# Rearranging the tail of a forgetting-attention layer: last logits, output products and gate products

## The edit

The last pair's logits are issued directly behind the weighing of the pair before, and the four Y products that stood ahead of them come later. The two first E products, which stood ahead of the last two Y products, come behind all of Y, with the others. The eight idle matmuls (`keep_up`: 4 calls on float32 operands) go. The second bank of Y is scaled in two quarters behind the first splits of x1 and no longer inside the post norm. The loads and splits of the tail are put in another order and partly in other places, p is loaded early to a place of its own, and one unit's remainder (G 0, 2) is made by VectorE and no longer by GpSimd. Cut to its core:

```diff
@@ -48,7 +48,6 @@
 FIRST_COLS, LATER_COLS = slice(0, CHUNK_W[0]), slice(CHUNK_W[0], 2 * CHUNK_W[0])
 FIRST_PARTS = (slice(0, 2 * P), slice(2 * P, 4 * P), slice(4 * P, T))
 WARM_UP = 13
-KEEP_UP = 4
 HALVED = (1, 2)
 X_PIECES = [(k, part) for k in range(1, KT)
             for part in ((slice(0, HALF), slice(HALF, T)) if k in HALVED else (slice(0, T),))]
@@ -81,8 +80,8 @@
     ("E", 1, 0): ("xqt", 1), ("Y", 0, 0): ("spare", 2), ("K", 6, 0): ("B", "ends"), ("Y", 1, 0): ("v0", 0),
     ("Y", 0, 1): ("v4", 1), ("K", 7, 0): ("A", "ends"), ("Y", 1, 1): ("v_8", 2), ("Y", 0, 2): ("B", 0), ("Y", 1, 2): ("x0", 1),
     ("Y", 0, 3): ("x4", "ends"), ("Y", 1, 3): ("x1", 2), ("E", 0, 0): ("x5", 0), ("G", 0, 0): ("x2", 1),
-    ("G", 0, 1): ("x6", "ends"), ("G", 0, 2): ("x3", 2), ("G", 0, 3): ("x7", 0), ("G", 1, 0): ("A", 1),
-    ("G", 1, 1): ("kt0", "ends"), ("G", 1, 2): ("spare", 2), ("G", 1, 3): ("v4", "rstd")}
+    ("G", 0, 1): ("x6", "ends"), ("G", 0, 2): ("x3", 2), ("G", 0, 3): ("x7", 0), ("G", 1, 0): ("A", "rstd"),
+    ("G", 1, 1): ("kt0", "mids"), ("G", 1, 2): ("spare", 1), ("G", 1, 3): ("v4", "ends")}
 SPLIT_AT += [FROM_K[u][0] for u in UNITS[FIRST_K:]]
 RAW_AT = [u % 3 if u < FIRST_Q else (0, 1, 2, "lp", "cb")[(u - FIRST_Q) % 5] if u < FIRST_K else FROM_K[UNITS[u]][1]
           for u in range(len(UNITS))]
@@ -96,7 +95,7 @@
 
 
 LO_DVE = [(kind == "V" and n < 2) or (u < FIRST_K and kind in "QZK" and u % 3 != 0)
-          or (kind, n) == ("G", 1) for u, (kind, n, i) in enumerate(UNITS)]
+          or (kind, n) == ("G", 1) or (kind, n, i) == ("G", 0, 2) for u, (kind, n, i) in enumerate(UNITS)]
 
 
 def valid(kt):
@@ -126,7 +125,7 @@
 TB, OB = 4, 6
 OZ_AT = 3 * P
 Q_BANK, Z_BANK = (2, 4), (5, 6)
-Y_BANK, E_BANK, G_BANK, X1_BANK = (7, 3), (0, 1), (2, 4, 6), (6, 5, 7, 3)
+Y_BANK, E_BANK, G_BANK, X1_BANK = (7, 3), (0, 1), (2, 4, 6), (5, 6, 7, 3)
 
 
 FINISH = (slice(0, HALF), slice(HALF, HALF + HALF // 2), slice(HALF + HALF // 2, D))
@@ -185,7 +184,7 @@
     out += [("mask", 0)]
     fill(KT)
     out += [("group", "Z", 1, k) for k in range(KT)] + [("z_gate", 1)]
-    out += [("v_split", 0)]
+    out += [("v_split", 0), ("p_load",)]
     fill(LEAD)
     for pr in range(PAIRS - 1):
         h0, h1 = 2 * pr, 2 * pr + 1
@@ -203,6 +202,7 @@
             split(("Y", 1, 2))
             out += [("mask", pr + 1)]
             load(("G", 0, 0))
+            out += [("xq_load",)]
         fill(3)
         out += [("turn", pr, 0), ("turn_split", pr, 0)]
         fill(1)
@@ -221,48 +221,44 @@
         fill(4)
 
     split(("Y", 0, 3))
-    load(("G", 0, 1))
     fill(6)
     out += [("k_drains",), ("weigh", h0), ("v_split", h1 + 1), ("weigh", h1), ("gate", pr)]
-    split(("Y", 1, 3), ("E", 0, 0))
-    load(("G", 0, 2), ("G", 0, 3))
-    fill(4)
+    load(("G", 1, 0), ("G", 0, 1))
+    split(("Y", 1, 3))
 
     pr, h0, h1 = PAIRS - 1, HEADS - 2, HEADS - 1
-    out += [("logits", pr), ("v_split", h1), ("late_load",), ("reduce", pr)]
-    split(("G", 0, 0))
-    load(("G", 1, 0), ("G", 1, 3))
-    out += [("exp", pr)]
+    out += [("logits", pr), ("v_split", h1)]
+    split(("E", 0, 0))
+    load(("G", 0, 2))
+    out += [("g_load",), ("reduce", pr)]
     fill(1)
-    out += [("gate_turn", pr - 1), ("gate_split", pr - 1)]
-    split(("G", 0, 1))
-    load(("G", 1, 1))
-    fill(3)
+    out += [("gate_turn", pr - 1), ("gate_split", pr - 1), ("exp", pr)]
+    fill(2)
     out += [("turn", pr, 0), ("turn_split", pr, 0)]
     fill(1)
     out += [("turn", pr, 1), ("turn_split", pr, 1)]
     fill(1)
-    out += [("turn", pr, 2), ("turn_split", pr, 2), ("p_split",), ("root_table",)]
-    split(("G", 0, 2))
-    load(("G", 1, 2))
-    split(("G", 0, 3))
-    fill(3)
+    out += [("turn", pr, 2), ("turn_split", pr, 2)]
+    load(("G", 1, 1), ("G", 0, 3))
+    split(("G", 0, 0))
+    out += [("p_split",)]
+    split(("G", 0, 1))
+    out += [("root_table",)]
+    fill(2)
     out += [("weigh", h0), ("weigh", h1), ("gate", pr)]
-    fill(1)
-    out += [("fill", "E", 0, 0, 0), ("gate_turn", pr), ("gate_split", pr), ("fill", "E", 0, 1, 0)]
+    load(("G", 1, 2), ("G", 1, 3))
     fill(2)
-    out += [("post_norm",)] + [("fill", "E", 0, h, 1) for h in range(2)] + [("gate_bias", 0), ("gate_bias", 1), ("keep_up",)]
-    out += [("x1_sum", 0), ("x1_turn", 0), ("x1_sum", 1), ("x1_turn", 1)]
-    for q in range(QUARTERS):
-        out += [("x1_split", q)]
-        if q == 0:
-            out += [("gate_bias", 2)]
-        if q + 2 < QUARTERS:
-            out += [("x1_sum", q + 2)]
-        split(*(("G", 1, i) for i in ((), (0, 1), (2,), (3,))[q]))
-        out += [("group", "G", 0, 2 * q + k) for k in range(2)]
-        if q + 2 < QUARTERS:
-            out += [("x1_turn", q + 2)]
+    out += [("hi", UNIT["G", 0, 2]), ("gate_turn", pr), ("gate_split", pr), ("lo", UNIT["G", 0, 2])]
+    split(("G", 0, 3), ("G", 1, 0))
+    out += [("hi", UNIT["G", 1, 1])]
+    fill(7)
+    out += [("post_norm",), ("fill", "E", 0, 0, 0), ("fill", "E", 0, 1, 0), ("fill", "E", 0, 0, 1), ("gate_bias", 0)]
+    out += [("x1_sum", 0), ("x1_turn", 0), ("fill", "E", 0, 1, 1), ("x1_sum", 1), ("x1_turn", 1), ("gate_bias", 1)]
+    out += [("x1_split", 0), ("x1_split", 1)] + [("group", "G", 0, k) for k in range(2)]
+    out += [("y_scale", 2), ("x1_sum", 2), ("hi", UNIT["G", 1, 2]), ("x1_turn", 2), ("y_scale", 3), ("x1_sum", 3)]
+    out += [("x1_split", 2), ("lo", UNIT["G", 1, 1])] + [("group", "G", 0, k) for k in range(2, 4)] + [("gate_bias", 2)]
+    out += [("hi", UNIT["G", 1, 3]), ("x1_turn", 3), ("x1_split", 3), ("lo", UNIT["G", 1, 2]), ("lo", UNIT["G", 1, 3])]
+    out += [("group", "G", 0, k) for k in range(4, KT)]
     out += [("sigmoid_table",), ("finish", 0)]
     for part in (1, 2):
         out += [("group", "G", part, k) for k in range(KT)] + [("finish", part)]
@@ -334,6 +330,7 @@
                         "pt": pt[:].rearrange("p a n -> p (a n)")[:, 0:2 * D].rearrange("p (h n) -> p h n", h=2)}
         raw_place = {0: wraw[:, 0], 1: wraw[:, 1], 2: wraw[:, 2], "lp": lp[:, T:2 * T], "cb": cb[:, T:2 * T], "rstd": rstd_b[:]}
         raw_place["ends"] = lpcb[:].rearrange("p (a n) -> p a n", a=2)[:, :, T + HALF:2 * T]
+        raw_place["mids"] = lpcb[:].rearrange("p (a n) -> p a n", a=2)[:, :, T:T + HALF]
 
         g_pre_sb, fl = x_head[:, 0:KT], x_head[:, KT:KT + P].rearrange("p (t n) -> p t n", t=TT)
 
@@ -375,7 +372,7 @@
         xq_raw, xq_first, q_nat = sz, rstd_b, lp[:, 0:T]
         early_cb, late_cb = cb[:, 0:T].rearrange("p (h n) -> p h n", h=2), cb[:, T:T + HALF]
         early_lp, late_lp = lp[:, 0:T].rearrange("p (h n) -> p h n", h=2), lp[:, T:T + HALF]
-        p_raw, p_sp = v[:, 4, D - PLE:D], kt_[:, 1, :, 0:PLE].rearrange("p s (k n) -> p s k n", k=PK)
+        p_raw, p_sp = x_head[:, KT:KT + PLE], kt_[:, 1, :, 0:PLE].rearrange("p s (k n) -> p s k n", k=PK)
         x1, yg, work = lp[:, 0:T], cb[:, 0:T], v[:, 0:2, 0:HALF]
         xq_last = mask_sb
         g_post_b = v[:, 0:4, D - 2 * P:D]
@@ -425,6 +422,10 @@
 
             return ps[:, LS, 0:LATE_W] if r == 2 else ps[:, TB + r, 0:EARLY_W]
 
+        def x1_place(n):
+
+            return ps[:, X1_BANK[n], 0:2 * P]
+
         def probs_part(s, r):
 
             return pt[:, s, 2 * EARLY_W:PROBS_W] if r == 2 else pt[:, s, r * EARLY_W:(r + 1) * EARLY_W]
@@ -460,6 +461,8 @@
                     sp.wait_ge(gate_dve, 6)
                 elif RAW_AT[u] == "rstd":
                     sp.wait_ge(k_whole, 2 * PAIRS)
+                elif RAW_AT[u] == "mids":
+                    sp.wait_ge(turned, 3 * PAIRS)
                 elif RAW_AT[u] == "ends":
                     for raw in ("lp", "cb"):
                         sp.wait_ge(*lo_done(max(w for w in range(FIRST_K) if RAW_AT[w] == raw)))
@@ -527,13 +530,16 @@
                     load_bias(a[0])
                 if what == "load":
                     load_unit(a[0])
-                if what == "late_load":
-                    sp.wait_ge(vs_lo, HEADS)
+                if what == "p_load":
+                    sp.wait_ge(fl_turned, 1)
                     sp.dma_start(p_raw.rearrange("p (k n) -> p k n", k=PK), p_t).then_inc(p_in, 16)
-                    sp.dma_start(g_post_b, g_post.rearrange("o (a n) -> o a n", a=4).to_broadcast([P, 4, 2 * P])).then_inc(g_post_in, 16)
+                if what == "xq_load":
                     sp.wait_ge(early_masked, PAIRS)
                     sp.wait_ge(late_masked, PAIRS)
                     sp.dma_start(xq_last[:], xq).then_inc(xq_last_in, 16)
+                if what == "g_load":
+                    sp.wait_ge(vs_lo, HEADS)
+                    sp.dma_start(g_post_b, g_post.rearrange("o (a n) -> o a n", a=4).to_broadcast([P, 4, 2 * P])).then_inc(g_post_in, 16)
             for n, part in enumerate(FINISH):
                 sp.wait_ge(g_add, n + 1)
                 sp.dma_start(out[:, part], yg[:, part]).then_inc(out_done, 16)
@@ -759,19 +765,16 @@
                 elif what == "gate_bias":
                     n = a[0]
```

(22 more changed lines are left out.)

## What the kernel has to compute

```python
def layer(x, p):                                   # x (1024, 1024), p (1024, 256), float32
    h = rmsnorm(x, ln_pre)
    q, k, v, z, fl = split(h @ w_in)               # 16 heads of 64
    cum = cumsum(log_sigmoid(fl + b_f))
    s = q @ k.T / 8 + cum[t] - cum[s]              # causal, per head
    o = softmax(s) @ v
    y = (o * silu(z)) @ w_out                      # "Y", the output products
    x = x + rmsnorm(y, ln_post)                    # "x1"
    gate = sigmoid(x @ w_gate + b_gate)            # "G", the gate products
    return x + (p @ w_ple) * gate                  # "E", the embedding products
```

## Baseline

| | before |
|---|---|
| time, median of three | 297.53 us |
| span of the profiled execution, slowest core | 291.1 us |
| spans of the eight cores | 288.5 to 291.1 us |
| TensorE busy | 283.2 us (97%) |
| VectorE, ScalarE, GpSimd busy | 139.4, 146.4, 127.3 us |
| granted TensorE clock in the tail | 1.00 in each stretch of 5 us from 240 us on |

### Profiler output for the unedited kernel

The page is one execution under the profiler, slowest core; times in us unless marked ns, Lnnn a source line. Parts: engine busy times, 40 slices in busy tenths (PEclk is TensorE's granted clock), DMA queues, the critical chain, the costliest instruction groups (busy, mean ns, idle before and its releaser), DMA issues.

```text
span 291.1 us, 4343 instructions; the slowest of 8 cores (288.5 to 291.1 us)
## 1 busy us (share of the span) xinstructions
PE 283.2 (97%) x1684; PEld 247.9 (85%) x1684; DVE 139.4 (48%) x274; ACT 146.4 (50%) x225; POOL 127.3 (44%) x78
## 2 busy tenths in 40 slices
PE   8989999999999999899999999999999999999894
PEld 8889999999999988788787878888787878877684
DVE  2565337114920374772635364373535454552782
ACT  4566696135311475846634334374544527655561
POOL 3000004820301133607855554649597865996300
PEclk9999999999999999999999999999999999999999
DMA  7999992372056259791421505052283707369601
GB/s 165 298 313 338 335 323 65 79 261 80 0 154 215 74 154 284 244 243 50 101 82 36 217 16 167 3 177 75 52 274 103 224 0 189 123 173 214 226 1 72
DMA packets 17444, 45.13 MB, mean 155 GB/s; under 512 B 2288, under 2 KB 3712, under 8 KB 17424
## 3 DMA queue, kind: packets, MB, share of 16 engines
q1 hardware_dynamic: 16688, 44.32, 49.9%
q10 hardware_dynamic: 432, 0.53, 0.9%
q0 software_dynamic: 304, 0.02, 0.2%
HBM read 44.25 MB, written 0.60 MB: 154 GB/s over the span
## 4 chain that ended last, share of the span: by engine, by line
PE 78%; DMA 7%; POOL 6%; ACT 3%; DVE 2%; SPq 1%; issue 1%; DVEq 0%; ACTq 0%
PE ps L678 37%; PE ps L616 29%; PE ps L750 4%; DMA v<-x_t 3%; DMA wraw<-w_units 2%; PE ps L716 2%; DMA v<-p_t 2%; PE ps L707 2%; POOL xh L549 2%; POOL xl L549 2%; PE ps L730 2%; PE ps L736 1%; POOL vs L549 1%; POOL lpcb L577 1%; POOL vs L581 1%; DVE vs L952 1%
## 5 line engine op out<-in xcount | busy, mean ns | idle before, releaser
L678 PE MATMUL ps<-xh,wsp 128*128 128x512 f32 x224 | 81.1, 413 | 0.0
L678 PEld LDWEIGHTS ps<-xh,wsp 128*128 128x128 f32 x224 | 42.2, 188 | 11.0 <-issue 2.5
L616 PE MATMUL ps<-wsp,xh 128*128 128x336 f32 (+2 forms) x192 | 45.7, 322 | 1.2 <-DVE wsp L952 1.2
L678 PE MATMUL ps<-xl,wsp 128*128 128x512 f32 x112 | 44.1, 394 | 0.0
L616 PEld LDWEIGHTS ps<-wsp,xh 128*128 128x128 f32 x192 | 33.2, 188 | 1.7 <-DVE wsp L952 1.5
L616 PE MATMUL ps<-wsp,xl 128*128 128x336 f32 (+2 forms) x96 | 30.8, 321 | 0.0
L914 ACT ACTIVATE lpcb<-lpcb,nmax 128x512 f32<-128x512 f32 x16 | 11.2, 725 | 26.1 <-DVE nmax L1102 26.1
L678 PEld LDWEIGHTS ps<-xl,wsp 128*128 128x128 f32 x112 | 21.3, 190 | 2.9
L581 POOL TENSOR_TENSOR vs<-v,vs 128x512 fp32r<-128x512 f32 x16 | 19.0, 1194 | 8.0 <-ACT vs L909 7.9
L577 POOL TENSOR_TENSOR lpcb<-lpcb,mask_sb 128x1024 f32<-128x1024 f32 x8 | 19.2, 2395 | 7.5 <-DMA lpcb<-scratch 7.5
L1071 DVE TENSOR_TENSOR ps<-ps,rstd_b 128x512 f32<-128x512 f32 x14 | 9.7, 696 | 26.1 <-PE ps L678 26.1
(11 more groups left out here) (199 smaller groups left out, 607.9 us busy)
## 6 DMA issues: line engine op xcount, KB each, us to landing
wraw<-w_units SPq DMA_DIRECT2D x29, 512.0 KB, 6.3
lpcb<-w_units SPq DMA_DIRECT2D x12, 512.0 KB, 6.4
lpcb<-x_n SPq DMA_DIRECT2D x8, 512.0 KB, 9.3
lpcb<-scratch SPq DMA_DIRECT2D x8, 512.0 KB, 5.6
v<-x_t SPq DMA_DIRECT2D x5, 512.0 KB, 12.0
lpcb<-scratch SPq DMA_DIRECT2D x16, 128.0 KB, 3.0
wraw<-w_units SPq DMA_DIRECT2D x4, 384.0 KB, 6.6
wraw<-w_units SPq DMA_DIRECT2D x4, 320.0 KB, 8.2
```

Of the source, the lines that this page charges most:

```text
L616: m = mm(ps[:, t, 0:w], (xh, xl)[S_HALF[e]][:, k, t * P:(t + 1) * P], w_cols(u, M_HALF[e], slice(k % 2 * w, (k % 2 + 1) * w)), start=(k == ...
L678: i = mm(into, lhs, rhs, start=(first and e == 0 and kind != "G"), stop=(last and e == MMS - 1))
```

## Measured

Slower: a run takes 1.7% more time than it did.

The changed kernel took 303.57 us (median of 4, 303.12 to 304.18) against 297.58 us for the kernel before in the same comparison: a ratio of 1.0167, with a 95% interval of 1.0122 to 1.0211 (the quotient of the two medians, 1.020, lies within it). It is slower, where about 2 us less had been forecast; whether by over 2% is not clear. Ratios, and the time of the changed kernel's second measurement further down, leave out executions in which cores of one die ran at a lower granted clock and which took over 5% longer.

The account below looks back on a forecast made before the run. TensorE was taken to bound the tail, with its granted clock 1.00 throughout. Gains of 1.1 + 0.26 + 0.81, less 0.1, about 2.1 us, gave 295.3 us, range 294.4 to 297.2 us.

Parts of the forecast that it names:

- the wait for loads: In the tail: logits some 2.8 us earlier without a wait, later quarters just in time; no load wait in the sum.
- the strongest way to the other side: Gate splits ahead of the post norm's squares: one landing 3 us late delays squares, x1 and gate products; 298.5 us.
- 1.1 us for the idle matmuls: In TensorE's tail, 272.31 to 273.47 us: the idle products go off the path, a gain of about 1.1 us.
- 0.26 and 0.81 us for two stops: TensorE's tail stops for the last gated heads (0.26 us) and the first quarter of x1 (0.81 us) should both go.
- The small new stop: Between the last transpose and the weighing, with only two products there instead of three: a cost of 0.1 to 0.2 us.

Follow-up runs that it names:

- the changed kernel's second measurement: The changed kernel, unaltered, timed again beside the kernel before on another chip: 297.59 us, ratio 1.0173.

## Review

### Why the prediction was wrong

- **Main cause.** The change puts ScalarE's splits of three gate weight units ahead of the post norm's squares. The first of them waits for a load that lands late: 4.75 us of waiting on the slowest core of the first profile, 5.37 us on that of a second execution on another chip. ScalarE takes its work in the order of the program, so the squares, x1 and its transposes wait behind a split whose product is needed only later. With these three splits and their remainders moved behind the first x1 splits (and those of two further units, already behind, a little further back), all loads untouched, the kernel took 0.993 of the time before (291.27 against 293.39 us), where the change as it is takes 1.0167 to 1.0173.

- **The size of it.** Against that repaired order, the changed kernel's slowest core on the second chip began its squares 4.3 us later (12.60 against 8.28 us behind the last weighing), its x1 transposes 4.85 us later (16.49 against 11.64), and its last gate group 7.85 us later (33.53 against 25.68). Of the first 4.85 us, 4.3 us are the wait for the load and 0.5 us stand between squares and transposes. The other 3.0 us are TensorE's clock: it stopped for 4.80 us, the granted clock was 0.50 behind the stop, and the stretch from the transposes to the last group took 17.04 us, against 14.04 us in the repaired order and 13.41 us on a core of the same execution whose clock held. With idle matmuls over the stop the clock stayed at 1.00 and that stretch took 13.3 to 13.4 us on all cores; the kernel then took 1.0068 of the time before.

- **A second, smaller wait.** Even where the load came soon enough for the squares, TensorE stopped for 1.2 to 1.3 us, since VectorE makes the remainder of unit (1, 0) ahead of the post norm's scaling, and was late with it: the remainder of unit (0, 2), which the change gave to VectorE, took 2.76 to 5.05 us beside GpSimd's, where one takes 1.21 us alone.

- **The step that failed** is the wait for loads, which the forecast put at nothing: it counted 2.1 us of gains and no wait on a transfer. It named the mechanism as the strongest way to the other side ("if one landed 3 us late, the squares, x1 and all gate products would wait", 298.5 us, or 298.4 us by its own terms), but ended its range at 297.2 us and so left that case out. The case was not a rare one. The profile page of the kernel before has the loads of such units, with their number, size and median time from issue to landing:

```profile
wraw<-w_units SPq DMA_DIRECT2D x29, 512.0 KB, 6.3
```

The kernel before issued the load of unit (0, 3) at least 8.7 us ahead of its split on its slowest core (issue by 258.08 us, split at 266.82 us). In both executions of the changed kernel it was issued between 0.7 us ahead of the last weighing's start and 0.6 us behind it, and ScalarE came to the split 4.4 us behind that start. That leaves 3.8 to 5.1 us, and the shortest time from issue to split on any of the sixteen cores was 5.3 us, the longest 9.4 us. So ScalarE waited on every core, for 0.2 to 5.4 us.

- **What stands ahead in the queue adds to it.** Three loads of 512 KB follow closely on each other there, and the one needed first is the third. With the needed unit issued ahead of one of the others, and one split fewer ahead of the squares, the kernel took 295.25 us instead of 297.59 us. With its place freed 1.2 us sooner, but the load of the post norm's weights delayed to just ahead of it, its issue came about 1 us later, it landed up to 12.6 us after its issue, and the kernel took 1.0266 of the time before.

- **A term left out even in that case:** the clock. The forecast priced a late load by its wait alone. Here the half clock added 3.0 us on the slowest core, and 3.1 to 3.7 us against cores whose clock held.

- **The forecast's gains were right in direction, and too large.** They were 1.1 us for the idle matmuls, 0.26 and 0.81 us for two stops, less 0.1 us, in all about 2.1 us. The repaired order took 2.1 us less than the kernel before in time (1.1 to 3.0 us by the interval), but the traces give less for the work itself. From the weighing of the last pair but one to the last gate product's group it took 36.14 to 36.24 us on every core, against 37.33 to 37.85 us before, a gain of 1.1 to 1.7 us; the median span of a core fell from 290.0 to 288.5 us. That the time fell by just the sum is in part luck. The stop of 0.26 us was one of four cores only (0.22 to 0.61 us), a new stop of 0.24 to 0.28 us stood ahead of the last x1 transpose, and some 0.5 us of the shortfall is not traced. The small new stop was looked for ahead of the last weighing, where TensorE's rows show none.

- **The idle matmuls** were booked as pure cost, 1.1 us. Taken out of the kernel before alone, they changed the time by a ratio of 1.0017 (0.9987 to 1.0047): the tail became 0.5 us shorter on three cores whose clock held, and longer on three cores where the granted clock fell to 0.50 behind stops of 0.4 to 0.8 us.

- **The lower clock early in the first profile** (0.81 to 0.84 between 20 and 40 us) is no part of it. On the other chip the changed kernel ran at 1.00 up to 250 us and the ratio was the same; the weighing of the last pair but one began at 247.7 us there (median of the cores), and at 252.8 us in the first profile. What sets that level is left open, and so is why the load's landing differs so much from core to core: in the second execution the two cores that issued it last, by up to 1 us, also waited longest, but from issue to split alone it took 5.3 us on one core and 9.4 us on another.

### What to carry to other kernels

On an engine that takes its work in program order, do not put a transfer's split ahead of the critical step unless that transfer has landed with room to spare on every core; put it behind, when its consumer allows. Check this before the change is made: take the time from the load's issue to the split that needs it in the new order, and hold it against the landing times that the profile before shows. Price a stop of TensorE twice, once for the wait and once for the clock behind it, and do not count idle matmuls as pure cost: in part they stand in a gap that stays when they go. Before freeing a load's place sooner, see which load stands ahead of it in the queue and what that one waits for.

### What the hardware showed beyond that

A 128x1024 subtraction of two SBUF operands took VectorE 1.21 us alone, 2.76 us while one of GpSimd's ran, and 5.05 us while two of GpSimd's, 2.40 us each, ran back to back (261.33 to 266.09 us on that core). Its start was at 262.13 us and it ended at 267.18 us, about 1.1 us behind the second. The Trainium skill, page "SBUF — State Buffer", section "Who interferes with whom", has that a VectorE instruction with two SBUF inputs contends with a GpSimd instruction that reads SBUF, and that whoever issues first gets the shared ports. The trace agrees as far as the first of GpSimd's goes, which ran before VectorE's started. The second began at 263.69 us, behind VectorE's start, and VectorE's waited for that one as well. Moving a remainder from GpSimd to VectorE does not take the two apart in time.

The granted clock's fall was not even. In one execution of the changed kernel, cores 2, 4, 5 and 7 all stopped for 1.2 to 1.3 us at the same place. On core 2 the stretch from the transposes to the last gate group then took 16.5 us, on the other three 13.4 us.
